# Two of four branch products of a mixer as three rounded products each

### Which function is being tuned?

```python
ys = jnp.stack([y_a, y_b, y_c, y_d])
branch = jnp.einsum('nbsc,ncd->bsnd', ys, w_branch)
gates = jax.nn.sigmoid(mg.reshape(B, S, N_BRANCH, D_MODEL))
merged = jnp.sum(gates * branch, axis=2)
return merged @ w_out
```

### What was edited?

The branches 0 and 2, which are the last four steps (m from 4 to 7), take rounded parts for their loads and their inputs. ScalarE rounds the branch output (`y_hi`) once for each branch and the two chunks of its load (`wb_hi`) in each step; VectorE subtracts to get `y_lo` and the rest of the load. TensorE makes three products where it made one. Room comes from a buffer of the recurrence that is done by then, and from a smaller scratch for DMA descriptors.

```diff
-        size = 26292
+        size = 25268
...
-        xc, la, ti, tmp4 = (arena.get(4, S) for _ in range(4))
+        with nc.sbuf_tensor("recurrence", [P, 4, S], F32) as recurrence:
+            tmp4 = recurrence[:, :, :]
+        y_lo, y_hi = (stack2.enter_context(nc.sbuf_tensor(n, [P, 4, S], F32R))[:, :, :] for n in ("y_lo", "y_hi"))
+        wb_hi = [stack2.enter_context(nc.sbuf_tensor(f"wb_hi{c}", [P, SLOT // 4], F32R))[:, :] for c in range(2)]
+        xc, la, ti = (arena.get(4, S) for _ in range(3))
...
+        ROUNDED_BRANCHES = (0, 2)
+        b_chunks = [(m, c) for m in range(4, 8) for c in range(2)]
...
+        def branch_chunk(m, c):
+
+            first, n, half, _ = MERGES[2 * m]
+            at = load.place[f"br{n}{half}"] * SLOT + c * 1024
+            return ring[:, at:at + 1024], wb_hi[c][:, 0:1024], ring_rest[:, at:at + 1024]
...
                 f = claim(("br", u))
+                if n in ROUNDED_BRANCHES:
+                    e.wait_ge(y_rested.sem, y_rested.at(n))
                 for k in range(4):
-                    t = e.matmul(f.ap, Y_OF[n][:, k, i * P:(i + 1) * P], wb[:, k, :], start=k == 0, stop=k == 3)
+                    rows = slice(i * P, (i + 1) * P)
+                    if n in ROUNDED_BRANCHES:
+                        if k % 2 == 0:
+                            e.wait_ge(branch_lo.sem, branch_lo.at((u // 2, k // 2)))
+                            _, wh, wl = (x.rearrange("p (k n) -> p k n", k=2) for x in branch_chunk(u // 2, k // 2))
+                        e.matmul(f.ap, y_lo[:, k, rows], wh[:, k % 2, :], start=k == 0, stop=False)
+                        e.matmul(f.ap, y_hi[:, k, rows], wh[:, k % 2, :], start=False, stop=False)
+                        t = e.matmul(f.ap, y_hi[:, k, rows], wl[:, k % 2, :], start=False, stop=k == 3)
+                    else:
+                        t = e.matmul(f.ap, Y_OF[n][:, k, rows], wb[:, k, :], start=k == 0, stop=k == 3)
...
+            def split_branch(m):
+
+                first, n, half, _ = MERGES[2 * m]
+                if m > 4:
+                    e.wait_ge(*released["br{1}{2}".format(*MERGES[2 * m - 2])])
+                if half == 0:
+                    if n == 0:
+                        e.wait_ge(mv2.sem, mv2.at("y0"))
+                    else:
+                        for j in range(4):
+                            own(bank[("so", j)])
+                    e.activation(y_hi, Y_OF[n], ACT.Copy).then_inc(y_parted.sem, y_parted.give(n))
+                e.wait_ge(load.sem(f"br{n}{half}"), load.value(f"br{n}{half}"))
+                for c in range(2):
+                    src, hi, _ = branch_chunk(m, c)
+                    e.activation(hi, src, ACT.Copy).then_inc(branch_hi.sem, branch_hi.give((m, c)))
+
             for m in range(8):
                 after = SPLIT2[9 + m]
+                if m >= 4:
+                    split_branch(m)
                 gate_tanh(2 * m)
                 gate_tanh(2 * m + 1)
                 split(after, 0, 1)
...
+            def split_branch(m):
+
+                first, n, half, _ = MERGES[2 * m]
+                if half == 0:
+                    e.wait_ge(y_parted.sem, y_parted.at(n))
+                    tt(y_lo, Y_OF[n], f32(y_hi), ALU.subtract).then_inc(y_rested.sem, y_rested.give(n))
+                for c in range(2):
+                    e.wait_ge(branch_hi.sem, branch_hi.at((m, c)))
+                    src, hi, lo = branch_chunk(m, c)
+                    tt(lo, src, f32(hi), ALU.subtract).then_inc(branch_lo.sem, branch_lo.give((m, c)))
+
             for m in range(8):
                 after = SPLIT2[9 + m]
+                if m >= 4:
+                    split_branch(m)
...
-    nc = _bacc.Bacc("TRN2", target_bir_lowering=False, num_devices=1)
+    nc = _bacc.Bacc("TRN2", target_bir_lowering=False, num_devices=1, dynamic_dma_scratch_size=1024)
```

More of the change, by code:

```diff
@@ L524, in build @@
         x_parted = Signals(sem("x_parted"), [(key, k) for key in ("hT2", "mergedT") for k in range(0, KD, 2)])
+        ROUNDED_BRANCHES = (0, 2)
+        b_chunks = [(m, c) for m in range(4, 8) for c in range(2)]
+        branch_hi, branch_lo = Signals(sem("branch_hi"), b_chunks), Signals(sem("branch_lo"), b_chunks)
+        y_parted, y_rested = Signals(sem("y_parted"), ROUNDED_BRANCHES), Signals(sem("y_rested"), ROUNDED_BRANCHES)
+        def branch_chunk(m, c):
+            first, n, half, _ = MERGES[2 * m]
+            at = load.place[f"br{n}{half}"] * SLOT + c * 1024
+            return ring[:, at:at + 1024], wb_hi[c][:, 0:1024], ring_rest[:, at:at + 1024]
         def chunk_of(name, c):
```

### What does the profiler show before the change?

One profiled execution on the slowest core, in us unless ns is written; L12 is line 12 of the kernel. 1 busy time (PEld: TensorE's weight loads), 2 busy tenths in 40 slices (PEclk: granted clock), 3 DMA queues, 4 the chain that ended last, 5 costly groups with the idle time before them and its releaser, 6 DMA issues.

```text
span 1006.1 us, 12310 instructions
## 1 busy us (share of the span) xinstructions
PE 949.8 (94%) x5044; PEld 550.6 (55%) x5044; DVE 449.8 (45%) x973; ACT 242.2 (24%) x472; POOL 40.8 (4%) x39
## 2 busy tenths in 40 slices
PE   6999989989999999979997999999998999999995
PEld 6845667554333333339996866666766333333332
DVE  4545577362223222247495767835266122222224
ACT  2421335020000000025455355432242010000002
POOL 1013220000000000000000000000000000000000
PEclk9999999989999999999999999999997999999998
DMA  9442220668999999984652233344487899999993
GB/s 366 167 167 84 84 84 1 251 267 345 431 427 426 428 427 427 425 346 142 259 206 107 84 126 126 126 161 170 171 353 301 367 427 427 427 427 429 427 429 145
DMA packets 21071, 276.45 MB, mean 275 GB/s; under 512 B 2448, under 2 KB 2704, under 8 KB 3856
## 3 DMA queue, kind: packets, MB, share of 16 engines
q1 hardware_dynamic: 20720, 273.54, 66.7%
q10 hardware_dynamic: 288, 2.02, 0.5%
HBM read 274.51 MB, written 1.05 MB: 274 GB/s over the span
## 4 chain that ended last, share of the span: by engine, by line
PE 82%; DMA 7%; DVE 7%; ACT 2%; issue 1%; POOL 0%; POOLq 0%; SPq 0%; DVEq 0%; ACTq 0%
PE bank L1145 20%; PE bank L1161 10%; PE bank L628 6%; PE bank L1336 6%; PE bank L668 4%; PE bank L669 4%; PE bank L670 4%; PE bank L643 3%; DMA weight_ring<-in_w_dn 3%; DMA more_slots<-in_w_dn 3%; PE bank L1116 2%; PE bank L1002 2%; PE bank L1181 2%; PE bank L703 2%; PE bank L705 2%; PE bank L704 2%
## 5 line engine op out<-in xcount | busy, mean ns | idle before, releaser
L1145 PE MATMUL bank<-more_slots,experts 128*64 128x512 f32 x592 | 134.3, 597 | 0.7 <-DMA more_slots<-in_w_gu 0.7
L1898 DVE TENSOR_TENSOR weight_rest<-weight_ring,w_hi 128x1024 fp32r<-128x1024 f32 (+1 forms) x72 | 83.9, 1193 | 64.7 <-ACT w_hi L1729 64.4
L1145 PE MATMUL bank<-weight_ring,experts 128*64 128x512 f32 x432 | 98.6, 598 | 0.5 <-DVE experts L1898 0.5
L1729 ACT ACTIVATE w_hi<-weight_ring 128x1024 fp32r<-128x1024 f32 (+1 forms) x72 | 71.7, 1033 | 51.5 <-DMA weight_ring<-in_w_in 21.3
L1683 ACT ACTIVATE yg_hi<-bank 128x512 fp32r<-128x512 f32 x32 | 18.8, 595 | 265.6 <-PE bank L1161 265.6
L1898 DVE TENSOR_TENSOR resid<-resid,bank 128x512 f32<-128x512 f32 x72 | 48.5, 682 | 76.2 <-PE bank L1182 67.4
L1898 DVE TENSOR_TENSOR experts<-bank,consts 128x512 f32<-128x512 f32 x40 | 27.3, 690 | 121.8 <-PE bank L1118 118.8
L1145 PEld LDWEIGHTS bank<-more_slots,experts 128*64 128x64 f32 x592 | 40.1, 137 | 74.0 <-issue 72.3
L668 PE MATMUL bank<-w_hi,x_lo 128*128 128x512 f32 (+1 forms) x176 | 70.7, 401 | 2.4 <-ACT mixers L1820 1.7
L669 PE MATMUL bank<-w_hi,x_hi 128*128 128x512 f32 (+1 forms) x176 | 68.6, 390 | 0.0
L670 PE MATMUL bank<-weight_rest,x_hi 128*128 128x512 f32 (+1 forms) x176 | 67.9, 386 | 0.0
(11 more groups left out here) (311 smaller groups left out, 1380.0 us busy)
## 6 DMA issues: line engine op xcount, KB each, us to landing
more_slots<-in_w_gu SPq DMA_DIRECT2D x37, 2048.0 KB, 18.2
weight_ring<-in_w_gu SPq DMA_DIRECT2D x27, 2048.0 KB, 16.8
more_slots<-in_w_dn SPq DMA_DIRECT2D x17, 2048.0 KB, 19.7
weight_ring<-in_w_dn SPq DMA_DIRECT2D x15, 2048.0 KB, 22.3
weight_ring<-in_w_mg SPq DMA_DIRECT2D x8, 2048.0 KB, 8.1
weight_ring<-in_w_in SPq DMA_DIRECT2D x6, 2048.0 KB, 9.1
weight_ring<-in_w_in_a SPq DMA_DIRECT2D x5, 2048.0 KB, 7.6
weight_ring<-in_w_out SPq DMA_DIRECT2D x4, 2048.0 KB, 7.7
```

What stands on the lines that cost most here:

```text
L1145: t = e.matmul(f.ap[H64[y], :], xg[:, 4 * h + d, 64 * y:64 * y + 64], w[:, y, d, :], start=h == 0 and d == 0, stop=h == 1 and d == 3)
L1729: e.activation(hi, src, ACT.Copy).then_inc(split_hi.sem, split_hi.give((name, c)))
L1898: return e.tensor_tensor(o, a, b, op)
```

### How long did it take before?

| | |
|---|---|
| Time, median of three (lowest to highest) | 1008.35 us (1007.18 to 1010.15) |
| Profiled execution | 1008.03 us |
| Its span | 1006.1 us |
| PE busy | 949.8 us (94%) |
| DVE (VectorE) busy | 449.8 us (45%) |
| ACT (ScalarE) busy | 242.2 us (24%) |
| Chain that ended last | PE 82%, DMA 7%, DVE 7%, ACT 2% |
| L1336, the branch products | 6% of the span in that chain |
| Granted TensorE clock, mean | 0.982 of full speed |

### What did the forecast say?

The prediction took TensorE to set the pace of the four steps: 1.30 us saved in each, 5.2 us in four, less 0.2 us for the last, gave 1003.4 us, with a range of 1001.0 to 1006.5 us.

### What happened to the run time?

About level: a run takes 0.43% less time than it did.

The kernel after takes 1004.95 us (median of 20 runs, 1002.02 to 1009.78); the kernel before, run beside it, took 1009.77 us (median of 20, 1006.35 to 1012.05). The ratio is 0.9957, with a 95% interval of 0.9942 to 0.9972: 0.43% less, or 4.3 us (2.8 to 5.9 by the interval). The two medians are 4.8 us apart. The profiled execution took 1007.01 us.

What follows compares the result with a forecast made beforehand.

Steps and rivals of the forecast that it cites:

- TensorE sets the pace of the four steps: Last four gate-and-branch steps of the second mixers: branch products follow 18.02 us apart, taking 6.87 us; the gate product fills the rest.
- The price: Branch products on TensorE: 0.86 us each becomes three rounded ones, 0.70 us; a step's 24 take 5.57 us, removing 1.30 us.
- The splits are free: Beside the path, at most 2.9 us on ScalarE and 3.5 us on VectorE a step fit idle 13.84 and 9.10 us.
- The last step gives a little less: End of the four steps: VectorE's merges already run close behind the branch product, so 0.2 us is taken off.
- The expert stage moves earlier as a whole: Behind the four steps: expert loads start when these steps free their buffers, so the whole stage moves earlier.
- The slower way: Four steps: load wait before tanh and splits outlast the gate product by 2.3 us each; 9 us added, 1012 us; slower 0.06.
- The size: Whole kernel: 5.2 us saved in four steps, 0.2 us taken off for the last; 1003.4 us predicted.

### Why was the prediction right?

The main cause of the gain is that TensorE needs less time for the branch product of a step: 5.57 us for 24 rounded products in place of 6.87 us for 8 in float32. When everything else of the change was kept and only these products were put back into float32, the kernel took 1009.05 us, a ratio of 0.9999 (0.9980 to 1.0017) to the kernel before, and each step took 18.0 us again instead of 16.7 us.

- **TensorE sets the pace of the four steps.** Right. A step lost 1.29 to 1.30 us, all that the product lost. With a third of the products left out as well, a step fell to 14.88 us, so TensorE still had the path.
- **The price: 0.86 us for one float32 product, 3 x 0.23 us for the three that replace it, 1.30 us a step.** Right; the products after start 0.23 us apart. The Trainium skill, in FP8 and Floating Point Precision, TensorE Precision Notes, states that true float32 takes four passes through the array. An estimate by that page, with one pass for a rounded product, is three quarters of the time of one in float32; the trace has 0.70 of 0.86 us, which is 0.81, as a rounded product takes 0.23 us and not a quarter of 0.86 us, which is 0.215.
- **The splits are free, up to 2.9 us more on ScalarE and 3.5 us more on VectorE in a step.** Right for the steps. ScalarE still waited 6.86 us and more before each tanh; with the splits made twice it waited 3.57 us at the least, and a step stayed at 16.72 us. VectorE's shortest wait for ScalarE's next split was 5.69 us between the steps after, and 1.91 us with the splits made twice.
- **The last step gives a little less, because VectorE's merges run close behind it.** Right in kind: 1.19 us instead of 1.30, where the 0.2 us taken off had it at 1.10. VectorE now works without a gap from 731.57 us until the merge is done, and with two products in place of three this step didn't get any shorter (9.33 us both times). So TensorE's path ends there: VectorE's own splits and merges, and not the branch product, now bound this step.
- **The expert stage moves earlier as a whole.** Right: from its first early load to the store of the result it took 262.67 us before and 262.47 us after.
- **The slower way, in which ScalarE waits for the branch load ahead of the tanh, by 2.3 us a step.** It did not come: ScalarE waited for such a load once, for 1.04 us, and after the split it still waited 9.85 us for the gate product.
- **The size.** The sum was 5.0 us. The four steps lost 5.07 us in the trace. The timed runs lost 4.3 us by the ratio (2.8 to 5.9 by the interval, which holds 5.0) and 4.8 us by the medians; why the ratio gives 0.7 us less than the sum was not traced. The forecast time of 1003.4 us is 1.55 us under the measured 1004.95, mainly since it starts from 1008.35 us, the median of three runs of the kernel before, and twenty gave 1009.77. One profile before against one after shows only 1.0 us, as the unchanged work ahead of the steps took 4.22 us more in the second. The new buffers don't bring this by themselves: the kernel with doubled splits has them too and reached the same point at 673.88 us, earlier than the kernel before (674.21), and that with all of the change but the float32 products put back at 674.93.

### What carries over to other kernels?

Where TensorE has the path, three rounded products in place of one in float32 save about a fifth of its time (0.86 to 0.70 us at 128x512), as long as ScalarE and VectorE have the idle time for the splits in that stage; look for it in the waits before their next work, not in the page's shares. The three leave out the product of the two rests (`y_lo` by the rest of the load), so such a form is not the full float32 product. A gain of half a per cent is hard to see in one span, because other stages vary by as much: compare the pace of the steps between two events of the same kind, where it stands to the hundredth. The last step of a stage has other limits than the rest; follow the work behind it on the other engines, since a faster product there may buy idle time and not time.

### What did the runs show of the hardware?

A faster branch product can cost TensorE its clock at the seam behind it. In front of the transposes TensorE was idle for 1.51 us before and 1.61 us after, and the granted clock stayed at 1.00 behind it. In the kernel with the splits made twice it was idle for 1.89 us, in that with two products for 3.47 us, and both times the clock fell: 0.91 on average over the next 18 us, with products 0.43 us apart at first, which is the 1.2 GHz level, instead of 0.23 at 2.4 GHz. In these two the time from the first early expert load to the store of the result was 264.27 and 264.11 us, in the other four kernels 261.43 to 262.67 us. The Trainium skill, in TensorE: Matmul & The Clock Gate, What's actually happening, describes a clock gate that halves the clock by how busy the array has been; the trace agrees on the two levels, with 0.43 against 0.23 us.

The length of the idle time just before doesn't decide alone whether the clock falls. In all six profiles TensorE is idle for 1.71 us ahead of the same gate product of the second mixers. Its timeline there, first in the kernel after, then in the one with the splits kept and float32 products:

```profile
535.75 0.77 PE L683 MATMUL bank<-w_hi,x_lo 128*128 128x512 f32 x1 [1.71 <-ACT mixers L1846]
536.32 0.63 PE L684 MATMUL bank<-w_hi,x_hi 128*128 128x512 f32 x1
536.74 0.63 PE L685 MATMUL bank<-weight_rest,x_hi 128*128 128x512 f32 x1
```

```profile
535.50 0.47 PE L683 MATMUL bank<-w_hi,x_lo 128*128 128x512 f32 x1 [1.71 <-ACT mixers L1844]
535.81 0.39 PE L684 MATMUL bank<-w_hi,x_hi 128*128 128x512 f32 x1
536.04 0.40 PE L685 MATMUL bank<-weight_rest,x_hi 128*128 128x512 f32 x1
```

The first runs at the 1.2 GHz level (0.42 to 0.43 us apart), the second at 2.4 GHz (0.23). The clock fell there in four of the six profiles and stayed in two, the float32 one and that with the splits made twice; behind an idle time of 3.82 or 3.83 us some 20 us later it fell in all six. What else decides isn't shown.

The clock also moves the time of work that no edit touched. In the stretch from 528 to 572 us it was 0.96 in those two kernels, 0.92 before and with only branch 2 rounded, and 0.84 after and with two products. The time between the same two loads of gate weights goes with it: 40.69 us in both of the first, 42.12 and 41.88 us, and 43.99 and 43.94 us. The start of step 4 lay between 673.88 and 678.74 us over the six profiles, a spread as large as the whole gain.
